# Up projection of a decoder block: one wait per sum of rows, sums in order of use, and a fourth output buffer for two late quads

## The chip, the cores and the metric

The kernel runs on all 8 cores of one Trainium2 chip. Each core works through half of one of four sequences (4096 tokens) by itself; the cores do not wait for each other. The metric is device time in microseconds (us) of the slowest core.

Engines are called PE (TensorE, matmuls; PEld is its weight loading), DVE (VectorE), ACT (ScalarE), POOL (GpSimd) and SP (SyncE, which here only issues transfers).

## What is computed

The part around the change, out of the reference:

```python
h = rmsnorm(x, pre_mlp_norm[l])
u = jnp.square(jax.nn.relu(h @ w_up[l]))      # (tokens, 1024) @ (1024, 4096)
x = x + rmsnorm(u @ w_down[l], post_mlp_norm[l])
```

Ahead of it stand retention, windowed attention and their output projections. Tokens per core are 4096, the width is 1024, the hidden width 4096. Matmuls are in bf16, sums in float32.

## The kernel before

The kernel goes through its 4096 tokens in stages: a prefix, a first and a second stage (attention and its projections), the **up pass** (`h @ w_up`, relu, square) and the **down pass** (`u @ w_down`). The change lies in the up pass, with a few waits at the start of the down pass.

**Tiles.** The up pass takes tokens in 8 groups of 512 and hidden columns in 8 slices of 512. One pair of group g and slice q is a *quad*; there are 64 (`quads[n] = (g, q)`). For each quad the 2x2 block product is made with 7 products instead of 8 (Winograd's form of Strassen's method). The products, numbered 1 to 7, run on PE in the order 4, 5, 6 of the quad before, 1, 2, 3, 7. Each is 8 matmuls of 128x128 weights by 256 columns, all from line L1556. Quad n uses three PSUM banks, 0 to 2 or 3 to 5 in turn.

**Sums of rows.** Products 4, 1, 3, 7 and 6 take their moving operand not from the activations `hT` but from sums and differences of blocks of them, `hb[g % 2][:, v]`, v = 2, 0, 1, 4, 3 in that order. A group has five such sums, made once by DVE (`dve_sums`, L1680) and used in all its quads. `hb` has two buffers, so the sums of group g are made while group g-1 is being multiplied. The table `hb_at` says in which quad: sum v of groups 3 to 6 in quad 8g-5+v, so that the last one (v = 4) is made in quad 8g-1, right ahead of the group's first quad; group 2 in quads 13 to 15, group 7 in quads 50 to 52. First quads of groups are n = 0, 2, 16, 24, 32, 40, 48 and 53. Ahead of its product 4 PE waits for all five sums:

```python
if q == 0:
    pe.wait_ge(ld_hT[g % 2], 16 * (g // 2 + 1))
    pe.wait_ge(ve_hb, 5 * (g + 1))
```

**What follows a product.** Per quad: ACT copies bank a into `ud` (L1618, `first`); DVE makes ud = ud - bank (L1707), uf (L1715), uf again (L1721), u11 (L1728) and the last uf (L1734); ACT takes relus (L1622, L1626, L1638, L1645) and two of the four squares (L1632), POOL the other two (L1769). In the quads that make sums, L1680 stands on DVE between L1721 and L1728. Product 7 waits for L1715 (`ve_f`), product 6 of the quad before, which runs in the next quad, for the relu L1645 (`ac_r`).

**Output buffers.** The squares go to `uo[n % 3]`, a ring of three. Its two halves are stored to HBM by two transfers of 256 KB (L1605, L1609, `u_store`). Up to quad 51 SP issues them; from quad 52 on (`NU = 52`) ACT does, behind its work for the quad after. A square of quad n waits until both stores of quad n-3 have landed (`st_u[n % 3]`). In the same stretch SP issues loads of the down pass (weights `wv`, L1877, and hidden tiles `uT`, L1881) as PE frees their places.

**Start of the down pass.** PE's products are L1895, 16 matmuls each of 512 columns. DVE's L2004 waits for every store of the up pass, because its output tile overlies the ring; the first group's product 7 waits for L2004.

Of the kernel before, what the change touches and what calls it, by code (L numbers as in the profile page):

```python
# [13 lines left out]
NT = 32  # L14
# [70 lines left out]
def build():  # L85
# [171 lines left out]
    u12 = sb.ring(2, [128, 512], F32, "u12")  # L257
    uo += sb.ring(2, [128, 2, 2, 512], BF16, "uo")
    assert sb.off <= top - 8192
    uout = sb([128, 7, 512], BF16, "uout")  # L260
    assert sb.off <= top - 4096

# [19 lines left out]
    y12 = sb.ring(2, [128, 512], F32, "y12")  # L282
    y21 = sb.ring(2, [128, 512], F32, "y21")
    assert sb.off == kb(186) and kb(200) <= top - 4096


    ld_ident, ld_gT, ld_sk = sem("ld_ident"), sem("ld_gT"), sem("ld_sk")
# [47 lines left out]
    pe_m, ac_s, ve_d, ve_f, ve_w, ve_m11, ve_m22 = [  # L335
        sem(n) for n in ("pe_m", "ac_s", "ve_d", "ve_f", "ve_w", "ve_m11", "ve_m22")]
    ac_r, ac_q, po_q = sem("ac_r"), sem("ac_q"), sem("po_q")
    st_u = st_xT

    def u_at(i, n):  # L340
        return 16 * len(range(i, NT, 3)) + 32 * n

# [5 lines left out]
    hb_at = {0: ((1, 3), (1, 4)), 13: ((2, 0), (2, 1)), 14: ((2, 2), (2, 3)), 15: ((2, 4),),  # L350
             50: ((7, 0),), 51: ((7, 1), (7, 2)), 52: ((7, 3), (7, 4))}
    hb_at.update({8 * g - 5 + v: ((g, v),) for g in range(3, 7) for v in range(5)})
    pe_at, r_at, q_at = {}, {}, {}
    for n in range(NQ):
        for m, p in ((n, 4), (n, 5), (n - 1, 6), (n, 1), (n, 2), (n, 3), (n, 7)):
# [1194 lines left out]
    def pe_up(pe):  # L1550

        def product(n, p, b, first, rhs):
            q = quads[n][1]
            for t in range(2):
                for k in range(4):
                    ins = pe.matmul(bank[b][:, t * 256:(t + 1) * 256], lhsT=wu[q][:, p - 1, k, t * 128:(t + 1) * 128],  # L1556
                                    rhs=rhs(k), start=(first and t == 0 and k == 0), stop=(t == 1 and k == 3),
                                    skip_group_check=not first)
            ins.then_inc(pe_m, 1)

        def sum6(n):
            pe.wait_ge(ac_r, r_at[n, 12])
            x = hb[quads[n][0] % 2]
            product(n, 6, 3 * (n % 2) + 1, False, lambda k: x[:, 3, k, :])

        for n in range(NQ):
            g, q = quads[n]
            a = 3 * (n % 2)
            x, y = hb[g % 2], hT[g % 2]
            if g == 0:  # L1570
                pe.wait_ge(ld_wt[q], 16)
            if q == 0:
                pe.wait_ge(ld_hT[g % 2], 16 * (g // 2 + 1))
                pe.wait_ge(ve_hb, 5 * (g + 1))
            if n == 0:
                pe.wait_ge(ac_sgr, 4 * NG)
                pe.wait_ge(ac_sgs, 4 * NG)
                pe.wait_ge(ve_t1, 4 * NG)
            elif n == 1:
                pe.wait_ge(ve_t2, 4 * NG)  # L1580
                pe.wait_ge(ve_btmp, 2 * (NT - 1))
            else:
                pe.wait_ge(ac_r, r_at[n - 2, 21])
            product(n, 4, a, True, lambda k: x[:, 2, k, :])
            if n >= 2:
                pe.wait_ge(ve_m22, n - 1)
            product(n, 5, a + 1, True, lambda k: y[:, 4 + k, 256:512])
            if n >= 1:
                sum6(n - 1)
            if n >= 2:  # L1590
                pe.wait_ge(ve_m11, n - 1)
            product(n, 1, a + 2, True, lambda k: x[:, 0, k, :])
            pe.wait_ge(ac_s, n + 1)
            product(n, 2, a, False, lambda k: y[:, k, 0:256])
            pe.wait_ge(ve_d, n + 1)
            product(n, 3, a + 1, False, lambda k: x[:, 1, k, :])
            pe.wait_ge(ve_f, n + 1)
            product(n, 7, a + 2, False, lambda k: x[:, 4, k, :])
        sum6(NQ - 1)

    def u_store(e, n):
        g, q = quads[n]
        e.wait_ge(ac_q, 2 * n + 1)
        e.wait_ge(po_q, q_at[n, 11])
        e.dma_start(out=u_d[2 * g][:, q, :], in_=uo[n % 3][:, 0].rearrange("p i f -> p (i f)")  # L1605
                    ).then_inc(st_u[n % 3], 16)
        e.wait_ge(ac_q, 2 * n + 2)
        e.wait_ge(po_q, q_at[n, 22])
        e.dma_start(out=u_d[2 * g + 1][:, q, :], in_=uo[n % 3][:, 1].rearrange("p i f -> p (i f)")  # L1609
                    ).then_inc(st_u[n % 3], 16)  # L1610

    def act_up(act):

        def first(n):
            act.wait_ge(pe_m, pe_at[n, 4])
            if n >= 2:
                act.wait_ge(ve_m11, n - 1)
            act.copy(out=ud[n % 2][:], in_=bank[3 * (n % 2)][:]).then_inc(ac_s, 1)  # L1618

        def relu11(n):  # L1620
            act.wait_ge(ve_m11, n + 1)
            act.activation(out=u11[n % 2][:], in_=u11[n % 2][:], func=AF.Relu).then_inc(ac_r, 1)  # L1622

        def relu22(n):
            act.wait_ge(ve_m22, n + 1)
            act.activation(out=uf[n % 2][:], in_=uf[n % 2][:], func=AF.Relu).then_inc(ac_r, 1)  # L1626

        def square(n, p, src, k, f):
            act.wait_ge(ac_r, r_at[n, p])
            if n >= 3:  # L1630
                act.wait_ge(st_u[n % 3], u_at(n % 3, n // 3))
            act.activation(out=uo[n % 3][:, k, f, :], in_=src[n % 2][:], func=AF.Square).then_inc(ac_q, 1)  # L1632

        def relu21(n):
            act.wait_ge(ve_w, n + 1)
            if n >= 2:
                act.wait_ge(ac_q, 2 * (n - 2) + 1)
            act.activation(out=u21[n % 2][:], in_=bank[3 * (n % 2)][:], func=AF.Relu).then_inc(ac_r, 1)  # L1638
            square(n, 21, u21, 0, 1)

        def relu12(n):
            act.wait_ge(pe_m, pe_at[n, 3])
            if n >= 2:
                act.wait_ge(ac_q, 2 * (n - 2) + 2)
            act.activation(out=u12[n % 2][:], in_=bank[3 * (n % 2) + 1][:], func=AF.Relu).then_inc(ac_r, 1)  # L1645
            square(n, 12, u12, 1, 0)

        act.wait_ge(ve_x1, 2 * (NT - 2))
        for n in range(NQ):
            if n == 1:  # L1650
                act.wait_ge(ve_x1, 2 * NT)
            if n == 2:
                act.wait_ge(st_x1[1], 16 * (NT // 4))
            first(n)
            if n >= 1:
                relu11(n - 1)
                relu22(n - 1)
            relu21(n)
            relu12(n)
            if n == 0 or n == 1:  # L1660
                act_x1(act, NT - 2 + n)
            if n == 2 or n == 4:
                load_wu(act, 5 + n // 2)
            if n > NU:
                u_store(act, n - 1)
        relu11(NQ - 1)
        relu22(NQ - 1)
        u_store(act, NQ - 1)

    def dve_sums(dve, g, v):  # L1670

        y = hT[g % 2]
        b11, b12, b21, b22 = y[:, 0:4, 0:256], y[:, 0:4, 256:512], y[:, 4:8, 0:256], y[:, 4:8, 256:512]
        a, b, op = ((b11, b22, ALU.add), (b12, b22, ALU.subtract), (b21, b11, ALU.subtract), (b11, b12, ALU.add),
                    (b21, b22, ALU.add))[v]
        if v == 0:
            dve.wait_ge(ld_hT[g % 2], 16 * (g // 2 + 1))
            if g >= 2:
                dve.wait_ge(pe_m, pe_at[last[g - 2], 6])
        dve.tensor_tensor(out=hb[g % 2][:, v], in0=a, in1=b, op=op).then_inc(ve_hb, 1)  # L1680

    def dve_u_sums(dve, g, p):
# [10 lines left out]
        if g >= 1:  # L1693
            dve.wait_ge(pe_m, pe_at[NQ + g - 1, p])
        elif p in (5, 1):
            dve.wait_ge(pe_m, pe_at[NQ - 6, 6])
        else:
            dve.wait_ge(pe_m, pe_at[NQ - 1, 6])
            dve.wait_ge(ac_q, 2 * NQ)
# [63 lines left out]
    def pool_up(pool):  # L1763

        def square(n, src, k):

            if n >= 3:
                pool.wait_ge(st_u[n % 3], u_at(n % 3, n // 3))
            pool.tensor_tensor(out=uo[n % 3][:, k, k, :], in0=src[n % 2][:], in1=src[n % 2][:], op=ALU.mult  # L1769
                               ).then_inc(po_q, 1)  # L1770

        def square11(n):
# [41 lines left out]
    def sp_up(sp):  # L1814
# [54 lines left out]
        sp.wait_ge(pe_m, pe_at[NQ - 1, 6])  # L1869
        sp_wv(sp, 7, 1)  # L1870
        sp_u(sp, 1)
        for i in range(3):
            sp.wait_ge(st_u[i], u_at(i, len(range(i, NQ, 3))))
        sp_cx(sp, 0)

    def sp_wv(sp, p, hf):
# [48 lines left out]
    def act_down(act):  # L1925

        def first(g):
            act.wait_ge(pe_m, pe_at[NQ + g, 4])
            if g >= 2:
                act.wait_ge(ve_m11, NQ + g - 1)  # L1930
            elif g == 0:
                act.wait_ge(pe_m, pe_at[NQ - 1, 6])
            act.copy(out=yd[g % 2][:], in_=bank[3 * (g % 2)][:]).then_inc(ac_s, 1)

        def square(src, g, n, col):
# [23 lines left out]
    def dve_down(dve):  # L1959
# [19 lines left out]
        for g in range(NG):  # L1979
# [19 lines left out]
            if g == 0:  # L1999
                dve.wait_ge(po_q, 2 * NQ)  # L2000
                dve.wait_ge(ac_q, 2 * NQ)
                for i in range(3):
                    dve.wait_ge(st_u[i], u_at(i, len(range(i, NQ, 3))))
            dve.tensor_tensor(out=yf[g % 2][:], in0=bank[a + 2][:], in1=yd[g % 2][:], op=ALU.add).then_inc(ve_f, 1)  # L2004
            if 0 < g and g + 1 < NG:
                dve_u_sums(dve, g + 1, 5)
# [158 lines left out]
```

## Time and profile before

| what | value |
|---|---|
| time of the kernel, median of 3 runs | 2001.54 us (1998.11 to 2006.95) |
| profiled execution, span of its slowest core (core 7) | 2001.2 us |
| spans of the 8 cores in it | 1991.5 to 2001.2 us |
| PE busy | 1940.2 us, 97% of the span |
| up pass, first to last matmul on core 7 | 1191.2 to 1601.0 us |

The profiled execution has no time of its own beside its spans; that of its slowest core is 0.3 us below the median of the runs. A row of a timeline gives start and duration in us, engine, line, operation, output and inputs, and in square brackets the idle time of the engine just before and what ended it.

### The profile page before, as it was taken

To read this page: it belongs to the slowest core of one execution; us is meant where nothing else is said; L and a number is where in the kernel's file an instruction comes from. 1 tells how busy PE (TensorE), PEld (TensorE's weight loads), DVE (VectorE), ACT (ScalarE), POOL (GpSimd) and SP (SyncE) were. 2 spreads that over 40 slices of the span, in tenths; PEclk is the share of its full clock that TensorE was granted. 3 is DMA by queue.
4 is the path that set the end of the run, shared out by engine and by line. 5 is a ranking of instruction groups with operands and counts; after the bars stand their busy time and mean duration, and the time that the engine had idled before them with its cause. 6 is when DMAs were issued, how large, how long until landed. Compare 5 with 4: busy or idle time off the path is not lost.

```text
span 2001.2 us, 49713 instructions; the slowest of 8 cores (1991.5 to 2001.2 us)
## 1 busy us (share of the span) xinstructions
PE 1940.2 (97%) x16428; PEld 1366.1 (68%) x16428; DVE 1182.2 (59%) x2283; ACT 838.6 (42%) x1820; POOL 786.3 (39%) x1008
## 2 busy tenths in 40 slices
PE   6998999999999999999999999999999999999997
PEld 3556667677777787787877878888888744444443
DVE  4875777777777634444443455666665555555553
ACT  4544555555555423233232336666666511111111
POOL 3403544444442245455522223666663222222221
PEclk9999999999999999999999999999999999999999
DMA  9959898988878996988446547566666874444441
GB/s 173 203 101 164 198 207 196 206 200 199 189 190 157 168 244 171 249 210 205 143 139 170 115 159 242 169 185 185 188 187 197 276 276 169 170 178 169 169 178 64
DMA packets 343578, 368.00 MB, mean 184 GB/s; under 512 B 214816, under 2 KB 269216, under 8 KB 338464
## 3 DMA queue, kind: packets, MB, share of 16 engines
q1 hardware_dynamic: 323712, 324.96, 59.2%
q0 software_dynamic: 15296, 22.55, 8.0%
q10 hardware_dynamic: 4320, 17.30, 2.6%
q8 instruction: 138, 2.26, 0.5%
q14 instruction: 112, 0.92, 0.2%
HBM read 210.87 MB, written 125.83 MB: 168 GB/s over the span
## 4 chain that ended last, share of the span: by engine, by line
PE 81%; DMA 6%; DVE 4%; issue 4%; ACT 3%; SPq 1%; POOL 0%; DVEq 0%; ACTq 0%; POOLq 0%
PE bank L1895 19%; PE bank L1556 12%; PE bank L1217 11%; PE bank L601 10%; PE bank L1210 8%; PE bank L595 7%; PE bank L1272 5%; DMA PTs<-P 2%; PE bank L403 2%; PE bank L413 2%; DMA xb<-xprev 1%; DMA u_s<-uo 1%; DVE uf L1715 1%; ACT P L824 1%; PE bank L720 1%
## 5 line engine op out<-in xcount | busy, mean ns | idle before, releaser
L1556 PE MATMUL bank<-hb,wu 128*128 128x256 bf16 x2560 | 303.7, 272 | 10.7 <-DVE hb L1680 4.6
L1895 PE MATMUL bank<-wv,uc 128*128 128x512 bf16 x1280 | 281.5, 379 | 0.3 <-issue 0.3
L1556 PEld LDWEIGHTS bank<-hb,wu 128*128 128x128 bf16 x2560 | 246.5, 98 | 49.1 <-issue 18.9
L601 PE MATMUL bank<-winA,xT 128*128 128x512 bf16 (+1 forms) x1288 | 247.7, 347 | 1.3 <-issue 1.3
L1217 PE MATMUL bank<-xTg,wg 128*128 128x256 bf16 x2048 | 235.3, 273 | 0.0
L1895 PEld LDWEIGHTS bank<-wv,uc 128*128 128x128 bf16 x1280 | 125.2, 98 | 151.5 <-issue 0.7
L1217 PEld LDWEIGHTS bank<-xTg,wg 128*128 128x128 bf16 x2048 | 200.6, 98 | 27.2
L595 PE MATMUL bank<-xT,winA 128*128 128x128 bf16 x3336 | 202.4, 219 | 1.7 <-DMA xT<-xs 1.7
L595 PEld LDWEIGHTS bank<-xT,winA 128*128 128x128 bf16 x3336 | 189.2, 98 | 9.1 <-issue 1.8
L601 PEld LDWEIGHTS bank<-winA,xT 128*128 128x128 bf16 x1288 | 114.0, 98 | 109.2 <-issue 3.0
L1419 POOL TENSOR_TENSOR mT<-t,t 128x512 bf16<-128x512 f32 x64 | 81.2, 1269 | 193.9 <-DVE t L1378 193.9
L1556 PE MATMUL bank<-hT,wu 128*128 128x256 bf16 x1024 | 132.7, 272 | 1.3 <-ACT ud L1618 1.0
L2037 POOL TENSOR_TENSOR dss<-dss 128x1 f32<-128x1 f32 x32 | 13.5, 423 | 292.6 <-ACT junk L1940 292.6
L824 ACT ACTIVATE P<-bank,nm 128x256 bf16<-128x256 f32 x256 | 105.5, 471 | 47.4 <-DVE nm L918 44.7
L1769 POOL TENSOR_TENSOR uo<-u 128x512 bf16<-128x512 f32 x64 | 68.5, 1070 | 142.8 <-ACT u L1622 142.8
L1210 PE MATMUL bank<-retTg,wro 128*128 128x256 bf16 x1024 | 122.2, 272 | 0.1
L1895 PE MATMUL bank<-wv,uT 128*128 128x512 bf16 x512 | 115.7, 379 | 0.0
L1272 PE MATMUL bank<-wo,mT 128*128 128x512 bf16 x512 | 113.3, 379 | 1.1 <-POOL mT L1419 1.1
L1707 DVE TENSOR_TENSOR ud<-ud,bank 128x512 f32<-128x512 f32 x64 | 44.0, 687 | 115.4 <-ACT ud L1618 95.1
L1375 DVE TENSOR_TENSOR t<-bank,sgr 128x512 f32<-128x512 f32 x64 | 44.2, 691 | 112.6 <-PE bank L1210 112.3
L918 DVE CUSTOM_DVE_ANT_0 bank<-bank,bias,nsink 128x256 f32<-128x256 f32 x256 | 108.7, 487 | 1.6 <-PE bank L691 1.5
L1556 PEld LDWEIGHTS bank<-hT,wu 128*128 128x128 bf16 x1024 | 99.3, 98 | 15.1 <-issue 3.8
(139 smaller groups left out, 3272.1 us busy)
## 6 DMA issues: line engine op xcount, KB each, us to landing
uT<-u_s SPq DMA_DIRECT2D x16, 2048.0 KB, 8.9
u_s<-uo SPq DMA_DIRECT2D x104, 256.0 KB, 3.4
xin<-x SPq DMA_DIRECT2D x32, 512.0 KB, 5.6
xres<-x SPq DMA_DIRECT2D x32, 512.0 KB, 5.6
out<-xres SPq DMA_DIRECT2D x32, 512.0 KB, 3.7
cx<-out SPq DMA_DIRECT2D x16, 1024.0 KB, 4.9
out<-cx SPq DMA_DIRECT2D x32, 512.0 KB, 2.9
wv<-wv_s SPq DMA_DIRECT2D x14, 1024.0 KB, 9.6
```

What stands on the lines that cost most here:

```text
L595: ins = pe.matmul(bank[b][:, t * 128:(t + 1) * 128], lhsT=lhs(k), rhs=xT[c % 3][:, k, :], start=(k == 0), stop=(k == 7))
L601: ins = pe.matmul(bank[b][:, off:off + n], lhsT=xT[c % 3][:, k, :], rhs=winA[:, k, c0:c0 + n], start=(k == 0), stop=(k == 7))
L824: ins = act.activation(out=P[:, half, g * 2 + r, :], in_=bank[(6 if half == 0 else 4) + g][:, r * 256:(r + 1) * 256], func=AF.Exp, scale=- ...
L918: dve.tensor_tensor_reduce(out=s, in0=s, in1=bias[:, h, :], scale=1.0, scalar=nsink[:, h:h + 1], op0=ALU.add, op1=ALU.min, accum_out=nm[c ...
L1210: ins = pe.matmul(bank[b][:, t * 256:(t + 1) * 256], lhsT=w[:, k, c0 + t * 128:c0 + (t + 1) * 128], rhs=src[:, k, :], start=(k == 0), stop ...
L1217: ins = pe.matmul(bank[b][:, t * 256:(t + 1) * 256].rearrange("p (c t) -> p c t", c=2), lhsT=wg[:, k, c0 + t * 128:c0 + (t + 1) * 128], rh ...
L1272: ins = pe.matmul(bank[4 + 2 * cc + ct][:], lhsT=mT[g % 2][:, dt, cc * 128:(cc + 1) * 128], rhs=wo[:, dt, ct * 512:(ct + 1) * 512], start= ...
L1375: dve.tensor_tensor(out=t1[n % 2][:], in0=bank[2][:], in1=sgr[n % 2][:], op=ALU.mult).then_inc(ve_t1, 1)
L1419: pool.tensor_tensor(out=mT[g % 2][:, 2 * j:2 * j + 2, :].rearrange("p k t -> p (k t)"), in0=t1[n % 2][:], in1=t2[n % 2][:], op=ALU.add).t ...
L1556: ins = pe.matmul(bank[b][:, t * 256:(t + 1) * 256], lhsT=wu[q][:, p - 1, k, t * 128:(t + 1) * 128], rhs=rhs(k), start=(first and t == 0 a ...
L1769: pool.tensor_tensor(out=uo[n % 3][:, k, k, :], in0=src[n % 2][:], in1=src[n % 2][:], op=ALU.mult).then_inc(po_q, 1)
L1895: ins = pe.matmul(bank[b][:], lhsT=lhs(k // 2, k % 2), rhs=wv[p][k // 8][:, k % 8, :], start=(first and k == 0), stop=(k == 15), skip_grou ...
```

## The change

1. **One wait per sum.** PE waits ahead of each product of a group's first quad for the one sum that this product reads, instead of for all five ahead of product 4.
2. **Order of the sums.** `dve_sums` now takes a place i and makes sum `sum_order[i]`, with the order 2, 0, 1, 4, 3. The places in `hb_at` stay as they were.
3. **Ring.** A fourth output buffer, `uo3`, of two halves of 2 KB per partition at places that are free late in the pass (one was used by the staging tile `uin`). Quads 54 and 58 write to it. From quad 54 the buffers go 3, 0, 1, 2, 3, 0, 1, 2, 0, 1, so that quads 55 to 61 wait for stores of four quads earlier, and quads 62 and 63 as before for those of three earlier. The waits on stores follow, in the down pass too, with a semaphore `st_u3` more.

```diff
+    uo.append([sb.at(kb(o), [128, 2, 512], BF16, "uo3")[:] for o in (54, 198)])
...
+    sum_order = (2, 0, 1, 4, 3)
+    first_of = {g: min(n for n in range(NQ) if quads[n][0] == g) for g in range(8)}
+
+    def hb_ready(g, v):
+        return 5 * g + sum_order.index(v) + 1
+
+    ub = [n % 3 for n in range(54)] + [3, 0, 1, 2, 3, 0, 1, 2, 0, 1]
+    u_no = [ub[:n + 1].count(ub[n]) for n in range(NQ)]
...
         def sum6(n):
+            g = quads[n][0]
+            if n == first_of[g]:
+                pe.wait_ge(ve_hb, hb_ready(g, 3))
             pe.wait_ge(ac_r, r_at[n, 12])
...
-            if q == 0:
+            new = n == first_of[g]
+            if new:
                 pe.wait_ge(ld_hT[g % 2], 16 * (g // 2 + 1))
-                pe.wait_ge(ve_hb, 5 * (g + 1))
+                pe.wait_ge(ve_hb, hb_ready(g, 2))
...
+            if new:
+                pe.wait_ge(ve_hb, hb_ready(g, 0))
             product(n, 1, a + 2, True, lambda k: x[:, 0, k, :])
...
+            if new:
+                pe.wait_ge(ve_hb, hb_ready(g, 1))
             product(n, 3, a + 1, False, lambda k: x[:, 1, k, :])
             pe.wait_ge(ve_f, n + 1)
+            if new:
+                pe.wait_ge(ve_hb, hb_ready(g, 4))
             product(n, 7, a + 2, False, lambda k: x[:, 4, k, :])
...
         def square(n, p, src, k, f):
             act.wait_ge(ac_r, r_at[n, p])
-            if n >= 3:
-                act.wait_ge(st_u[n % 3], u_at(n % 3, n // 3))
-            act.activation(out=uo[n % 3][:, k, f, :], in_=src[n % 2][:], func=AF.Square).then_inc(ac_q, 1)
+            if u_no[n] >= 2:
+                act.wait_ge(st_u[ub[n]], u_at(ub[n], u_no[n] - 1))
+            elif ub[n] == 3:
+                act.wait_ge(po_wp, 7 * 32)
+                act.wait_ge(ve_h, NT)
+            act.activation(out=uo[ub[n]][k][:, f, :], in_=src[n % 2][:], func=AF.Square).then_inc(ac_q, 1)
...
-    def dve_sums(dve, g, v):
-
+    def dve_sums(dve, g, i):
+
+        v = sum_order[i]
...
-        if v == 0:
+        if i == 0:
```

How it stands on the engines. First PE at the start of group 2 (quad 16). Of each product the first matmul is shown; seven more without a wait follow each. `hb_139_182` is the buffer of the new group's sums, `hb_148_191` that of the old group. Before:

```order
L1556 MATMUL bank0<-hb_139_182,wu_135_178 128x256 [waits ld_hT0,ve_hb,ac_r]
...
L1556 MATMUL bank2<-hb_139_182,wu_135_178 128x256 [waits ve_m11]
...
L1556 MATMUL bank1<-hb_139_182,wu_135_178 128x256 [waits ve_d]
...
L1556 MATMUL bank2<-hb_139_182,wu_135_178 128x256 [waits ve_f]
...
L1556 MATMUL bank1<-hb_139_182,wu_135_178 128x256 [waits ac_r]
```

The same products after the change:

```order
L1566 MATMUL bank0<-hb_139_182,wu_135_178 128x256 [waits ld_hT0,ve_hb,ac_r]
...
L1566 MATMUL bank2<-hb_139_182,wu_135_178 128x256 [waits ve_m11,ve_hb]
...
L1566 MATMUL bank1<-hb_139_182,wu_135_178 128x256 [waits ve_d,ve_hb]
...
L1566 MATMUL bank2<-hb_139_182,wu_135_178 128x256 [waits ve_f,ve_hb]
...
L1566 MATMUL bank1<-hb_139_182,wu_135_178 128x256 [waits ve_hb,ac_r]
```

No matmul has moved. The wait on `ve_hb` of the first row is now for one sum instead of five, and products 1, 3, 7 and 6 have one each.

Then ACT at quad 59, where it squares, stores for quad 58 and starts on quad 60. Before:

```order
L1638 ACTIVATE u21_163_206<-bank3 128x512 [waits ve_w,ac_q]
L1632 ACTIVATE uo_167_210<-u21_163_206 128x512 [waits ac_r,st_xTu2]
L1645 ACTIVATE u12_165_208<-bank4 128x512 [waits pe_m,ac_q]
L1632 ACTIVATE uo_167_210<-u12_165_208 128x512 [waits ac_r,st_xTu2]
L1605 DMA u_s<-uo_166_209 128x1024 [waits ac_q,po_q]
L1609 DMA u_s<-uo_166_209 128x1024 [waits ac_q,po_q]
L1618 COPY ud_156_199<-bank0 128x512 [waits pe_m,ve_m11]
```

After:

```order
L1661 ACTIVATE u21_163_206<-bank3 128x512 [waits ve_w,ac_q]
L1655 ACTIVATE uo_155_198<-u21_163_206 128x512 [waits ac_r,st_xTu0]
L1668 ACTIVATE u12_165_208<-bank4 128x512 [waits pe_m,ac_q]
L1655 ACTIVATE uo_155_198<-u12_165_208 128x512 [waits ac_r,st_xTu0]
L1625 DMA u_s<-uo3_202_245 128x1024 [waits ac_q,po_q]
L1629 DMA u_s<-uo3_203_246 128x1024 [waits ac_q,po_q]
L1638 COPY ud_156_199<-bank0 128x512 [waits pe_m,ve_m11]
```

The order is the same. The squares of quad 59 go to buffer 0, last stored for quad 55, instead of buffer 2, last stored for quad 56; the stores of quad 58 come out of the new buffer.

## Rows read from the trace of the kernel before

**Rows 1.** The page: span, and busy time of PE (share, instructions).

```profile
span 2001.2 us, 49713 instructions; the slowest of 8 cores (1991.5 to 2001.2 us)
PE 1940.2 (97%) x16428; PEld 1366.1 (68%) x16428; DVE 1182.2 (59%) x2283; ACT 838.6 (42%) x1820; POOL 786.3 (39%) x1008
```

**Rows 2.** Busy times, down pass: length, five engines, granted clock, DMA share, GB/s.

```profile
1640.00:1800.00 160.00, 160.00 (x743) 72.53 (x742) 86.48 (x106) 23.86 (x63) 35.51 (x56) 1.00 0.48 179
```

**Rows 3.** PE's waits, 1190 to 1606 us: total, times, longest.

```profile
PE bank L1556 <- DVE hb L1680: 4.6, 6, 1.1
PE bank L1556 <- ACT u L1645: 3.5, 3, 1.8
```

**Rows 4.** Timeline, quads 0 and 1: products back to back.

```profile
1191.21 1.04 PE L1556 MATMUL bank<-hb,wu 128*128 128x256 bf16 x8
1192.08 1.04 PE L1556 MATMUL bank<-hT,wu 128*128 128x256 bf16 x8
...
1202.99 1.91 PE L1556 MATMUL bank<-hb,wu 128*128 128x256 bf16 x16 [0.15 <-DVE uf L1715]
```

**Rows 5.** Timeline, end of quad 15 and start of quad 16.

```profile
1290.31 1.20 DVE L1680 TENSOR_TENSOR hb<-hT 128x1024 bf16<-128x1024 bf16 x1
...
1291.43 0.68 DVE L1728 TENSOR_TENSOR u<-bank,ud 128x512 f32<-128x512 f32 x1
...
1291.76 1.03 PE L1556 MATMUL bank<-hb,wu 128*128 128x256 bf16 x8 [0.77 <-DVE hb L1680]
...
1293.82 0.69 DVE L1707 TENSOR_TENSOR ud<-ud,bank 128x512 f32<-128x512 f32 x1 [1.71 <-PE bank L1556]
```

**Rows 6.** Timeline of DVE, quads 50 to 53 (L1715 once per quad).

```profile
1507.48 0.69 DVE L1715 TENSOR_TENSOR uf<-bank,ud 128x512 f32<-128x512 f32 x1
...
1513.60 0.68 DVE L1715 TENSOR_TENSOR uf<-bank,ud 128x512 f32<-128x512 f32 x1
1515.00 1.80 DVE L1680 TENSOR_TENSOR hb<-hT 128x1024 bf16<-128x1024 bf16 x2
1519.72 0.68 DVE L1715 TENSOR_TENSOR uf<-bank,ud 128x512 f32<-128x512 f32 x1
...
1527.06 0.69 DVE L1715 TENSOR_TENSOR uf<-bank,ud 128x512 f32<-128x512 f32 x1 [0.25 <-PE bank L1556]
```

**Rows 7.** ACT's waits for stores, 1500 to 1610 us: core 7, core 3.

```profile
ACT uo L1632 <- DMA u_s<-uo: 2.0, 2, 1.5
...
ACT uo L1632 <- DMA u_s<-uo: 5.5, 3, 2.6
```


**Rows 8.** Timeline of DVE, quads 58, 59 and 60.

```profile
1561.68 0.68 DVE L1715 TENSOR_TENSOR uf<-bank,ud 128x512 f32<-128x512 f32 x1
1568.37 0.68 DVE L1715 TENSOR_TENSOR uf<-bank,ud 128x512 f32<-128x512 f32 x1
1576.41 0.68 DVE L1715 TENSOR_TENSOR uf<-bank,ud 128x512 f32<-128x512 f32 x1
```

**Rows 9.** Chain of waits and timeline at quads 57 and 59.

```profile
1559.08 12.94 DMA u_s<-uo
...
1557.22 0.63 ACT L1632 ACTIVATE uo<-u 128x512 bf16<-128x512 f32 x1 [0.52 <-DMA u_s<-uo]
...
1572.10 0.63 ACT L1632 ACTIVATE uo<-u 128x512 bf16<-128x512 f32 x1 [1.51 <-DMA u_s<-uo]
```

**Rows 10.** Landing of stores on core 3; POOL's last use of `uin`, core 7.

```profile
DMA to landing us min/median/max: 2.1/5.2/15.0
...
1498.13 1.16 POOL L1790 CAST uout<-uin 128x512 bf16<-128x512 f32 x2
```

**Rows 11.** Timeline, start of the down pass.

```profile
1606.19 0.33 ACTq L1609 DMA_DIRECT2D u_s<-uo  x1
...
1617.71 0.69 DVE L2004 TENSOR_TENSOR f<-bank,f 128x512 f32<-128x512 f32 x1 [8.78 <-DMA u_s<-uo]
...
1618.76 7.07 PE L1895 MATMUL bank<-wv,uc 128*128 128x512 bf16 x32 [0.26 <-issue]
```

More of the change, by code:

```diff
@@ L259, in build @@
     assert sb.off <= top - 8192
+    uo = [[t[:, 0], t[:, 1]] for t in uo]
     uout = sb([128, 7, 512], BF16, "uout")
@@ L337, in build @@
     ac_r, ac_q, po_q = sem("ac_r"), sem("ac_q"), sem("po_q")
-    st_u = st_xT
+    st_u = st_xT + [sem("st_u3")]
     def u_at(i, n):
-        return 16 * len(range(i, NT, 3)) + 32 * n
+        return (16 * len(range(i, NT, 3)) if i < 3 else 0) + 32 * n
     NQ = 64
@@ L1604, in u_store @@
         e.wait_ge(po_q, q_at[n, 11])
-        e.dma_start(out=u_d[2 * g][:, q, :], in_=uo[n % 3][:, 0].rearrange("p i f -> p (i f)")
-                    ).then_inc(st_u[n % 3], 16)
+        e.dma_start(out=u_d[2 * g][:, q, :], in_=uo[ub[n]][0].rearrange("p i f -> p (i f)")
+                    ).then_inc(st_u[ub[n]], 16)
         e.wait_ge(ac_q, 2 * n + 2)
         e.wait_ge(po_q, q_at[n, 22])
-        e.dma_start(out=u_d[2 * g + 1][:, q, :], in_=uo[n % 3][:, 1].rearrange("p i f -> p (i f)")
-                    ).then_inc(st_u[n % 3], 16)
+        e.dma_start(out=u_d[2 * g + 1][:, q, :], in_=uo[ub[n]][1].rearrange("p i f -> p (i f)")
+                    ).then_inc(st_u[ub[n]], 16)
     def act_up(act):
@@ L1696, in dve_u_sums @@
             dve.wait_ge(pe_m, pe_at[NQ - 6, 6])
+            if p == 1:
+                dve.wait_ge(st_u[3], u_at(3, ub.count(3)))
         else:
@@ L1765, in square @@
         def square(n, src, k):
-            if n >= 3:
-                pool.wait_ge(st_u[n % 3], u_at(n % 3, n // 3))
-            pool.tensor_tensor(out=uo[n % 3][:, k, k, :], in0=src[n % 2][:], in1=src[n % 2][:], op=ALU.mult
+            if u_no[n] >= 2:
+                pool.wait_ge(st_u[ub[n]], u_at(ub[n], u_no[n] - 1))
+            elif ub[n] == 3:
+                pool.wait_ge(ve_h, NT)
+            pool.tensor_tensor(out=uo[ub[n]][k][:, k, :], in0=src[n % 2][:], in1=src[n % 2][:], op=ALU.mult
                                ).then_inc(po_q, 1)
@@ L1871, in sp_up @@
         sp_u(sp, 1)
-        for i in range(3):
-            sp.wait_ge(st_u[i], u_at(i, len(range(i, NQ, 3))))
+        for i in range(4):
+            sp.wait_ge(st_u[i], u_at(i, ub.count(i)))
         sp_cx(sp, 0)
@@ L1932, in first @@
                 act.wait_ge(pe_m, pe_at[NQ - 1, 6])
+            elif g == 1:
+                act.wait_ge(st_u[3], u_at(3, ub.count(3)))
             act.copy(out=yd[g % 2][:], in_=bank[3 * (g % 2)][:]).then_inc(ac_s, 1)
@@ L2001, in dve_down @@
                 dve.wait_ge(ac_q, 2 * NQ)
-                for i in range(3):
-                    dve.wait_ge(st_u[i], u_at(i, len(range(i, NQ, 3))))
+                for i in range(4):
+                    dve.wait_ge(st_u[i], u_at(i, ub.count(i)))
             dve.tensor_tensor(out=yf[g % 2][:], in0=bank[a + 2][:], in1=yd[g % 2][:], op=ALU.add).then_inc(ve_f, 1)
```

## The prediction

> **What bounds the kernel now.** I read the page first. PE is busy 1940.2 of 2001.2 us, 97% [rows 1]; what can be won without taking matmuls away is time in which PE stands still. Then PE's waits in the up pass, which say who ended them: 4.6 us in 6 waits for a sum of rows (`hb`, L1680), and 3.5 us in 3 waits for the relu L1645 that product 6 needs [rows 3]. Then the timeline at one place of each kind, to see what else is late there, and the stretches of the down pass, to see if time won earlier reaches the end. From 1640 to 1800 us PE is busy 160.00 of 160 at a granted clock of 1.00, its upper level of 2.4 GHz [rows 2], so whatever moves the entry of the down pass moves the end by as much. The 6 waits for sums are one at each of the group starts 16, 24, 32, 40, 48 and 53.
>
> **Part 1, one wait per sum.** What does one of these waits cost? Products that follow each other without a gap start 0.87 us apart (1192.08 less 1191.21), while each is shown busy for 1.04 us [rows 4]. The idle time in front of a product therefore leaves out 0.17 us of what PE loses. The six waits cost 4.6 + 6 x 0.17 = 5.6 us. One of them can be checked by the distance of L1715 in neighbouring quads: 6.12 us from quad 50 to 51 and from 51 to 52, 7.34 us from 52 to 53 [rows 6], so 1.22 us; by the other way it is the longest wait, 1.1 + 0.17 = 1.27 us.
>
> What becomes of the waits? In the new order product 4 needs the sum that DVE makes first, five quads ahead in groups 3 to 6 and three ahead in groups 2 and 7. Product 1 needs the second, product 3 the third, product 7 the fourth. The fourth is made one quad ahead; in group 7, whose last two sums both stand in quad 52, it is the former of the two. The fifth, still made right ahead of the group's first quad, is needed by product 6, which runs in the quad behind: more than 6 us later. At quad 16 the last sum starts at 1290.31 and takes 1.20 us, then L1728 runs, and PE's product 4 starts at 1291.76 [rows 5]. Afterwards it starts 0.94 us earlier (0.77 idle + 0.17), at 1290.8.
>
> Is something else late then? PE being earlier, DVE's L1707 is wanted earlier too. DVE had stood idle for 1.71 us ahead of it, waiting for PE [rows 5]; with PE 0.94 us earlier 0.8 us of this are left, so DVE is not late. The strongest sign is that DVE makes sums in quads 50 and 51 as well, two of them in 51 (1.80 us for both), and the quads behind come at the plain distance of 6.12 us [rows 6]. A sum on DVE costs PE nothing unless PE waits for it. Group starts then become quads like these. I take the whole 5.6 us. Bounds: nothing, if a wait takes their place; 5.6 us at most.
>
> **The added waits.** Five waits per group start stand where one stood, four of them on products that had waits already. Where several waits are all met they cost nothing that the trace shows: product 7 of quad 1 and product 4 of quad 2, the latter a group start with waits for `hT`, `hb` and a relu, run as one piece of 16 matmuls in 1.91 us, which is 0.87 + 1.04 [rows 4]. Zero; behind the waiting matmul only PE's own products queue. The order of sums changes no count and no size.
>
> **Part 2, the ring.** Late in the pass ACT's squares wait for stores: 2.0 us in two waits on core 7, 5.5 us in three on core 3 [rows 7]. On core 7 they are 0.52 us in quad 57 and 1.51 us in quad 59; the second ends with the store issued at 1559.08, which took 12.94 us [rows 9]. Behind the square ACT has L1645, for which product 6 waits. Of PE's 3.5 us for L1645 one wait of 1.8 us [rows 3] is the last product 6 of the pass, which nothing is left to cover and the change doesn't touch; 1.7 us are the other two. The distance of L1715 says the same of the larger one: 6.69 us from quad 58 to 59, 8.04 us from 59 to 60 [rows 8], 1.35 us more. I take 1.7 us for the two.
>
> With the fourth buffer quad 57 looks at the stores of quad 53 and quad 59 at those of quad 55, one quad or 6.7 us more of time each. The store that held quad 59 landed at 1572.0 and its buffer is wanted by quad 60, at 1570.6 + 6.7 = 1577.3 less what is won: some 4 us to spare. Even the longest landing of core 3, 15.0 us [rows 10], is shorter than the 11.5 us from issue to need (1559.1 to 1572.1 - 1.5 = 1570.6) plus 6.7 = 18.2 us. So these waits go. Bounds: 0, and on a core like core 3, if PE loses in the proportion of core 7 (1.7 for ACT's 2.0), 5.5 x 1.7 / 2.0 = 4.7 us; core 7 sets the time and had 1.7.
>
> The new waits on ACT and POOL at quad 54 (`po_wp`, `ve_h`) are for work long done: POOL's last use of `uin` starts at 1498.13 [rows 10], five quads before. Those on `st_u3` in the down pass are for stores of quad 58, issued behind ACT's squares of quad 59, the first of which runs at 1572.10 [rows 9]; with some 1.5 us until the issue and a landing of 15.0 us that is 1589. The first instruction that could feel them is a DVE sum behind L1721 of quad 63, not before 1576.41 + 3 x 6.7 = 1596.5 [rows 8]. Zero, with 7 us of cover.
>
> A rule of the Trainium skill speaks against this part: "DMA: Bandwidth & Descriptors", section "Issuing engines are not separate DMA queues", says that transfers run on the same 16 DMA engines and interleave, whichever engine issued them, so ACT's stores share with SP's loads, and another buffer speeds up no store. By that alone the 1.7 us would only move on, and the sum would be 5.6 us.
>
> **Sum.** 5.6 + 1.7 = 7.3 us. Against the profiled execution that is 2001.2 - 7.3 = 1993.9 us. Its span is 0.3 us below the median of the runs, 2001.54; from the median it gives **1994.2 us**, 0.36% less. The three runs spread by 8.9 us, and I take 0.5% as what a measurement of this kernel can tell from no change, so the likeliest result is real but inside that band.
>
> **Rivals.**
> - *The ring gives nothing: 1995.9 us.* The stores come later as PE comes earlier, and the wait of quad 59 turns up at quads 62 and 63, which still reuse a buffer after three quads with 11.5 us. For it: the landing of 12.94 us shows a backlog [rows 9]. Against it: before, quads 62 and 63 reuse at the same distance, and core 7 has only the two waits named. It is this mechanism that the rule above feeds. 2001.5 - 5.6 = 1995.9. Chance 0.14.
> - *A deeper backlog on the slowest core: about 1991.2 us.* Which core waits how long for stores differs from core to core. If a core like core 3 sets the time, 5.6 + 4.7 = 10.3 us go. Against it: core 7 was slowest with the smaller wait. Chance 0.10.
> - *The sums' wait only changes its product: about 1999.8 us.* If product 3 or 7 then waited for DVE, the 5.6 us would stay and the ring alone would give 1.7. For it: DVE is the engine with work in front (L1680, then L1728, at 1291.43). Against it: the 0.8 us left ahead of L1707. Chance 0.07.
> - *Slower, by way of the down pass: 2002 us and more.* L2004 waits for the last store of the pass; it was issued at 1606.19, DVE stood idle 8.78 us for it, and PE already idles 0.26 us at product 7 [rows 11]. All cover is used up, so each further us until the landing is lost on PE one for one. To undo 7.3 us the last landing, some 11.5 us after its issue, would have to take 18.8 us. The longest of core 3 is 15.0 [rows 10], which would cost 3.5 us and leave a gain of 3.8. What queues ahead of this store, the loads of the last quads, is bound to the same quads as before, so nothing drives it there. Chance 0.04.
>
> **From cases to numbers.** My forecast holds 0.65, the four rivals 0.14, 0.10, 0.07 and 0.04. The forecast's own range, from the runs' spread to either side, is 1991 to 1998. The first rival lies within it, and the second needs it stretched to 1989.5; the high end takes in the third, 2000.5. Faster by over 0.5% means under 1991.5: about half of the second rival's chance and the low tail of the forecast, together 0.15. Slower by over 0.5% is over 2011.5: 0.02. Within 0.5%: 0.83.
>
> **What the profile after would show.** In PE's waits the group with DVE `hb` is gone, and the distance of L1715's successor from quad 52 to 53 is 6.1 us. ACT's wait for stores is gone or below 0.5 us, and PE's wait for the relu is 1.8 us in one piece. The up pass, from its first to its last matmul, is 7.3 us shorter, and DVE still waits 8 to 9 us for the last store with PE idle under half a us behind it. I would be wrong if PE waits for `hb` at products 1, 3 or 7, if waits for stores turn up at quads 62 and 63, or if the up pass is shorter but the gap at the down pass's first product 7 has grown.

## The result and the profile after

The changed kernel takes 0.9971 of the time before, 95% interval [0.9964, 0.9979]: 1998.65 us median beside 2004.76 us of the kernel before (22 runs each, medians over all of them). That is 5.8 us less (4.2 to 7.2) at the 2001.5 us from which the forecast started, 0.29%, inside the band of 0.5% to which the forecast gave the chance 0.83. On that footing the time is 1995.7 us, inside the forecast's own range of 1991 to 1998 us. The gain is real and 1.5 us smaller than the 7.3 us of the sum, which lies just outside the interval. In a second set of runs (f1 below) the ratio was 0.9978 [0.9968, 0.9987], 4.4 us less. Some comparisons hold executions in which a die ran at a lower clock; the ratios leave these out, the medians don't.

The page of the kernel after, slowest core 0, beside [rows 1]:

```profile
span 1995.7 us, 49751 instructions; the slowest of 8 cores (1990.1 to 1995.7 us)
PE 1940.6 (97%) x16428; PEld 1366.5 (68%) x16428; DVE 1182.8 (59%) x2283; ACT 837.9 (42%) x1820; POOL 788.2 (39%) x1008
```

Before the change, PE's waits at product 2 for ACT's copy of bank a were these on core 7 (1190 to 1606 us, as [rows 3]):

```profile
PE bank L1556 <- ACT ud L1618: 1.0, 2, 0.6
```

PE's waits from 1180 to 1606 us on core 7 after, to be read beside this and [rows 3] (the matmul line is now L1566, the relu ahead of product 6 L1668, the copy of bank a ahead of product 2 L1638, and L1715 has become L1741):

```profile
PE bank L1566 <- ACT ud L1638: 2.2, 5, 0.7
PE bank L1566 <- ACT u L1668: 2.1, 2, 1.8
PE bank L1566 <- DVE uf L1741: 1.5, 10, 0.2
```

The six waits for sums are gone, and two of the three for the relu have become one of 0.3. New in size is the first row: PE waits at product 2 for ACT's copy, 2.2 us in five waits where there had been 1.0 us in two. The timeline of DVE on core 7 after, quads 50 to 54, beside [rows 6]:

```profile
1500.04 0.68 DVE L1741 TENSOR_TENSOR uf<-bank,ud 128x512 f32<-128x512 f32 x1
...
1506.15 0.68 DVE L1741 TENSOR_TENSOR uf<-bank,ud 128x512 f32<-128x512 f32 x1
...
1512.26 0.69 DVE L1741 TENSOR_TENSOR uf<-bank,ud 128x512 f32<-128x512 f32 x1
...
1518.37 0.68 DVE L1741 TENSOR_TENSOR uf<-bank,ud 128x512 f32<-128x512 f32 x1
...
1526.12 0.68 DVE L1741 TENSOR_TENSOR uf<-bank,ud 128x512 f32<-128x512 f32 x1
```

From quad 52 to 53 it is now 6.11 us, as between all the quads ahead: the group start costs nothing. From 53 to 54 it is 7.75 us, where it had been 7.17 (1527.06 to 1534.23). The timeline of ACT at that place, core 7 after:

```profile
1522.28 0.63 ACT L1655 ACTIVATE uo<-u 128x512 bf16<-128x512 f32 x1
1522.41 0.33 ACTq L1625 DMA_DIRECT2D u_s<-uo  x1
1522.88 1.13 ACTq L1629 DMA_DIRECT2D u_s<-uo  x1
1524.16 0.59 ACT L1638 COPY ud<-bank 128x512 f32<-128x512 f32 x1 [1.25 <-PE bank L1566]
```

and PE behind it:

```profile
1524.89 1.03 PE L1566 MATMUL bank<-hT,wu 128*128 128x256 bf16 x8 [0.70 <-ACT ud L1638]
```

These are ACT's first stores, those of quad 52. The issue of the second takes 1.13 us instead of 0.34. ACT's copy stands behind it, product 2 waits for the copy, and 0.87 us of PE go. Before, the same issue took 0.52 us:

```profile
1531.60 0.52 ACTq L1609 DMA_DIRECT2D u_s<-uo  x1
```

What is different is the distance to SP's first two loads of the down pass, 1 MB each. Before they are issued from 1522.26, 8.9 us ahead of ACT's first store at 1531.13; after, SP's timeline has them here:

```profile
1514.81 0.86 SPq L1905 DMA_DIRECT2D wv<-wv_s  x2
```

That is 7.6 us ahead of 1522.41. The distances are the same on all eight cores, 8.9 us before and 7.6 after. (On core 7 before, the second of the two loads was itself held, 3.25 us for the pair; on the other seven cores before, and on all after, the pair took 0.9 us.) The 1.3 us in between are those won at group start 53: PE and ACT come earlier, the loads, which SP issues behind POOL's squares of quad 51, do not.

Since the slowest core of a run changes, and the up pass begins up to 10 us apart on the cores, I compare **the up pass: from its first to its last matmul, mean over the 8 cores** of the profiled execution. The other columns are times of PE lost ahead of products (start of the product less that of the matmul before it, less 0.109 us), summed over the pass and averaged over the cores (the last product 6 of the pass, 1.9 us before and after, is left out), and how long ACT's sequencer spends on its 24 issues of stores. The last row is a second profile of the same changed kernel.

| kernel | up pass | group starts | product 6, quads 53 on | product 2, quads 53 on | of it quad 54 | quads up to 52, else | ACT's issues |
|---|---|---|---|---|---|---|---|
| before | 410.1 us | 5.3 | 4.1 | 1.7 | 0.27 | 2.8 | 9.1 |
| after | 404.5 us | 0.0 | 2.1 | 3.0 | 0.79 | 3.2 | 10.3 |
| after, again (f1) | 404.3 us | 0.0 | 2.1 | 2.3 | 0.64 | 3.7 | 9.5 |

5.3 us at the group starts and 2.0 at product 6 are won, 1.4 at product 2 and 0.5 in earlier quads are handed back; with the rest (0.1 us) the columns give 5.4 of the 5.6 us by which the pass is shorter. The two profiles of the changed kernel say how far to trust such figures: they differ by 0.2 us in the pass, 0.7 at product 2 and 0.8 in ACT's issues. Of the kernel before there is one profile alone, and its core 3, with 414.1 us, adds 0.6 us to the mean.

### The profile page after: what moved, and what is told of

The parts are those of the page before. It is cut to its first block, busy times and chain, and to the rows that moved or that the text cites. A ratio compares the mean times of both kernels' runs of the same rounds, so it can differ in the third digit from the quotient of the medians.

```text
span 1995.7 us, 49751 instructions; the slowest of 8 cores (1990.1 to 1995.7 us)
## 1 busy us (share of the span) xinstructions
PE 1940.6 (97%) x16428; PEld 1366.5 (68%) x16428; DVE 1182.8 (59%) x2283; ACT 837.9 (42%) x1820; POOL 788.2 (39%) x1008
## 4 chain that ended last, share of the span: by engine, by line
PE 87%; DMA 5%; DVE 2%; issue 2%; ACT 2%; SPq 1%; POOL 1%; ACTq 0%; DVEq 0%; POOLq 0%
PE bank L1923 18%; PE bank L1566 18%; PE bank L1227 11%; PE bank L611 10%; PE bank L1220 8%; PE bank L605 8%; PE bank L1282 5%; DMA PTs<-P 3%; PE bank L413 2%; PE bank L423 2%; DMA xb<-xprev 1%; ACT P L834 1%; PE bank L730 1%; PE bank L701 1%; PE bank L740 1%
## 5 line engine op out<-in xcount | busy, mean ns | idle before, releaser
L1566 PE MATMUL bank<-hb,wu 128*128 128x256 bf16 x2560 | 302.6, 272 | 4.5 <-ACT u L1668 2.1
L1566 PEld LDWEIGHTS bank<-hb,wu 128*128 128x128 bf16 x2560 | 246.1, 98 | 42.7 <-issue 11.7
L1566 PE MATMUL bank<-hT,wu 128*128 128x256 bf16 x1024 | 132.7, 272 | 2.1 <-ACT ud L1638 1.9
L1566 PEld LDWEIGHTS bank<-hT,wu 128*128 128x128 bf16 x1024 | 99.3, 98 | 16.1 <-issue 4.7
L1970 ACT ACTIVATE junk<-bank 128x512 bf16<-128x512 f32 x32 | 19.1, 597 | 214.5 <-DVE y L2041 182.0
```

## The experiments

Theory A: part of what was won comes back because ACT's sequencer is held while it issues stores next to SP's loads, so that the copy behind comes late. Theory B: each part gives its full price, and the shortfall is chance of the runs. Each ratio is against the kernel before, timed beside it. Each up pass is from one profile, so differences of some 0.5 us between kernels say nothing by themselves: with the change's own up pass there are 404.5 (after), 404.3 (f1) and 404.0 us (e9, whose edit acts behind the pass).

**e1: the change without its ring.**

```diff
-    ub = [n % 3 for n in range(54)] + [3, 0, 1, 2, 3, 0, 1, 2, 0, 1]
+    ub = [n % 3 for n in range(64)]
```

(and the waits on `st_u3` gone)

> The change without its ring: one wait per sum and the new order, three output buffers as before. Theory A (what was won at the group starts is partly handed back at the late quads, because ACT's issue of a store is held while SP's loads queue, and ACT's copy and with it product 2 come later): the six waits for sums gone, the up pass 4 to 5 us shorter than before on the mean of the cores, waits of ACT's squares for stores as before (2 to 3 us a core), and PE's waits for the copy of bank a larger than before. Theory B (the shortfall of the whole change is chance of the runs; each part gives its full price): up pass 5.4 us shorter, no wait larger than before. Time: 0.9973 to 0.9980 of before.

Ratio 0.9974 [0.9965, 0.9984]; up pass 405.3 us, 4.8 us less than before. PE's waits on core 7:

```profile
PE bank L1566 <- ACT u L1668: 3.3, 3, 1.8
PE bank L1566 <- DVE uf L1739: 1.7, 11, 0.2
PE bank L1566 <- ACT ud L1638: 1.6, 4, 0.5
```

The group starts are free on all cores (0.0 of 5.3 us), product 2 of quad 54 loses 0.47 us on the mean instead of 0.27, and 0.5 us more are lost in the quads up to 52. Theory A's "4 to 5 us" holds, though 4.8 us lie too near B's 5.4 for one profile to decide between them.

**e2: the ring alone.**

```diff
-    sum_order = (2, 0, 1, 4, 3)
+    sum_order = (0, 1, 2, 3, 4)
...
-                pe.wait_ge(ve_hb, hb_ready(g, 2))
+                pe.wait_ge(ve_hb, 5 * (g + 1))
```

(and the four other waits on `ve_hb` gone)

> The ring of the change alone: PE waits for all five sums ahead of a group as before, sums in the old order. Both theories: the six waits of 4.6 us stay. Theory A: ACT's waits for stores are gone, but its held issues of stores grow, so the up pass is 0 to 1.5 us shorter than before. Theory B: 2.2 us shorter on the mean of the cores. Time: 0.9988 to 1.0000 of before.

Ratio 0.9999 [0.9988, 1.0011]; up pass 408.3 us, 1.8 less. The time can't tell this from nothing, the trace can: on core 7

```profile
PE bank L1566 <- DVE hb L1696: 5.1, 6, 1.1
PE bank L1566 <- ACT u L1660: 3.0, 3, 1.8
```

the waits for sums stand, and ACT waits for no store any more. Here theory A's "0 to 1.5 us" was too low and B's 2.2 a little high: alone, the ring keeps nearly its price, and ACT's issues do not grow (8.8 us against 9.1). Alone the parts give 4.8 + 1.8 = 6.6 us, together 5.6 (5.8 in f1, 6.1 in e9). The difference shows at product 2: it loses 2.0 us in e1 and 1.6 in e2, but 3.0 with both (2.3 in f1, 2.4 in e9). The part at quad 54 is there in e1 already, with PE's gain at group start 53; what comes on top when both parts are in, 0.1 to 0.7 us in later quads, was not traced to a cause.

**e3: the sums in their old order,** each product with a wait of its own.

```diff
-    sum_order = (2, 0, 1, 4, 3)
+    sum_order = (0, 1, 2, 3, 4)
```

> The change with the sums made in the old order 0, 1, 2, 3, 4, each product still waiting for its own sum only. By the trace product 7, which then needs the sum made last, runs some 5.2 us behind product 4, and product 4 had lost only 0.7 to 1.3 us to that sum; so no product should wait, and the time should be that of the whole change, 0.9971 of before. If the order matters, PE waits for sums reappear at products 3 or 7 and some of the 5.6 us with them.

Ratio 0.9972 [0.9962, 0.9981]; up pass 404.3 us. On its slowest core, and on every other, PE has no wait for a sum:

```profile
PE bank L1566 <- ACT u L1668: 2.1, 2, 1.8
PE bank L1566 <- DVE uf L1741: 1.7, 11, 0.2
PE bank L1566 <- ACT ud L1638: 1.3, 3, 0.5
```

The reordering gives nothing. Taking the wait apart is enough, since product 4 then needs the third sum, made two or three quads ahead, and product 7 the last, 5.2 us behind product 4.

**e4: SP's first two loads at quad 50 instead of 53.**

```diff
-            if n == NQ - 11:
+            if n == NQ - 14:
                 sp.wait_ge(st_wp, 16 * 32)
                 sp_wv(sp, 4, 0)
                 sp_wv(sp, 4, 1)
```

> The change with SP's first two loads of the down pass (the weights of its product 4, 2 MB) issued three quads earlier, at quad 50 instead of 53, so that they are done when ACT issues its first store. Theory A: ACT's first pair of issues falls from 1.2 us to 0.67 us on the mean of the cores, the wait at product 2 of quad 54 (0.2 to 1.3 us) goes to under 0.3 us, and the up pass is 0.5 to 0.8 us shorter than with the change; time 0.9968 of before. Theory B: the wait at quad 54 stays as it is.

Ratio 0.9979 [0.9966, 0.9993], not to be told from the change; up pass 403.9 us, 0.5 less, which is within what profiles of one kernel differ by. The timeline of ACT at its first stores, core 7:

```profile
1529.11 0.33 ACTq L1625 DMA_DIRECT2D u_s<-uo  x1
1529.58 0.34 ACTq L1629 DMA_DIRECT2D u_s<-uo  x1
1530.07 0.59 ACT L1638 COPY ud<-bank 128x512 f32<-128x512 f32 x1 [0.46 <-PE bank L1566]
```

0.34 us, and the same on six other cores (0.65 on core 5; on core 4 the loads went out 8.1 us behind ACT's first store instead of ahead of it); the loss at product 2 of quad 54 is 0.12 us on the mean instead of 0.79. That difference is no chance of one profile: with the loads 7.6 us ahead the loss was 0.47 to 0.79 us in five profiles (after, f1, e1, where two cores had 6.1 and 7.0 us, e3 and e9), with 8.9 us 0.27 (before) and 0.10 (e2). Theory A holds at this place: with the loads away from it the issue is not held. Against B this is the clearest of the runs. But it is worth half a us only; over all late quads product 2 still loses 2.3 us in e4, as in f1.

**e5: SP issues the stores of quads 52 to 62,** ACT only those of quad 63. **e6: the same with the early loads of e4.**

```diff
-NU = 52
+NU = 63
```

> The change with SP instead of ACT issuing the stores of quads 52 to 62 as well. With ACT each late quad takes 6.68 us instead of 6.11, PE waiting 0.32 us at product 7, 0.18 us at product 6 and often more at product 2 for ACT's copy. Theory A (ACT's issues, free or held, are what stretches the late quads): those waits go, and the up pass is 5 to 7 us shorter than with the change, 0.9940 to 0.9950 of before. Rival C: SP's issues are held by its own loads (1 to 3 us a pair), so stores come later, ACT's squares wait for stores again even with four buffers, and less than half of the 6 us is left; the down pass's first product 7 could wait longer too.

> As the one before, with SP's first two loads of the down pass issued at quad 50 instead of 53 besides. Theory A: as before or up to 0.7 us shorter, since nothing is held at quad 53 any more. Rival C: again waits for stores, a little fewer at quads 53 to 56. Time 0.9935 to 0.9950 of before.

e5: 0.9938 [0.9920, 0.9956]; e6: 0.9933 [0.9915, 0.9951], in a second set (f2) 0.9939 [0.9927, 0.9951]. The up pass is 396.3 us in both, 8.2 us less than with the change (8.0 and 7.7 by f1's and e9's pass). Part of the expectation was too low: ACT's issues had taken 8.2 us, not the 5 to 7. Three products of each late quad wait for work that stands behind them. From quad 53 on product 2 had lost 3.0 us, product 6 2.1 and product 7, which is in no column of the table, 3.2 (3.1 before the change too); in e5 these are 0.0, 0.3 and 0.0. In f2's timeline of DVE, core 7, quads 58 to 60, to be read beside [rows 8]:

```profile
1546.02 0.68 DVE L1741 TENSOR_TENSOR uf<-bank,ud 128x512 f32<-128x512 f32 x1
1552.13 0.68 DVE L1741 TENSOR_TENSOR uf<-bank,ud 128x512 f32<-128x512 f32 x1
1558.24 0.69 DVE L1741 TENSOR_TENSOR uf<-bank,ud 128x512 f32<-128x512 f32 x1
```

these late quads run at 6.11 us as the earlier ones, where the change has 6.68 and more. Rival C, that SP's own loads hold the stores, shows nothing in the up pass but a wait of 0.3 us for a store on one core each of e5 and e6. The stores' landing shows at the start of the down pass. DVE's wait there and PE's, e6 on core 6:

```profile
1609.19 0.69 DVE L2034 TENSOR_TENSOR f<-bank,f 128x512 f32<-128x512 f32 x1 [10.93 <-DMA u_s<-uo]
```

```profile
1610.25 5.95 PE L1923 MATMUL bank<-wv,uc 128*128 128x512 bf16 x19 [2.42 <-DVE f L2034]
```

The first product 7 loses 1.6 us on the mean of the cores (1.2 in f2), against 0.3 us before and 0.2 us with the change. This is the mechanism of the prediction's fourth rival: a pass that ends 8 us earlier has its last stores still under way.

**e7: SP's stores with the ring of three.** (`NU = 63` in e1.)

> SP issues the late stores, and the ring is the one of three of the kernel before; waits and order of the sums as changed. If the fourth buffer pays only because stores land late, its worth should be larger here, since SP's stores stand behind its loads: ACT's squares wait 3 us or more in all for stores at quads 55 to 61, and the up pass is 2 to 5 us longer than with four buffers and SP's stores. If SP's stores land as early as ACT's, the two differ by under 1 us.

Ratio 0.9958 [0.9940, 0.9975]; up pass 397.5 us, 1.3 us over e5. The expectation of 2 to 5 us was wrong. ACT waits for a store on six of the eight cores, once on each, for 2.6 us at most. On core 3 it is

```profile
ACT uo L1655 <- DMA u_s<-uo: 2.3, 1, 2.3
```

The fourth buffer is worth 0.8 to 1.8 us of the up pass with either issuer (1.8 alone, 0.8 to 1.3 on top of the sums, 1.3 here); the ratios of e7 and e5 can't tell such a difference.

**e8: e6 with DVE's wait split. e9: the change with the same split.** L2034 writes over buffer 2 only; the other buffers lie under tiles that are written later.

```diff
-                for i in range(4):
-                    dve.wait_ge(st_u[i], u_at(i, ub.count(i)))
+                dve.wait_ge(st_u[2], u_at(2, ub.count(2)))
...
+            if g == 0:
+                for i in (0, 1, 3):
+                    dve.wait_ge(st_u[i], u_at(i, ub.count(i)))
             dve.tensor_tensor(out=y21[g % 2][:], in0=bank[a][:], in1=gpml[:, 0:512], op=ALU.mult).then_inc(ve_btmp, 1)
```

> SP's stores and the early loads as in e6, and DVE's wait at the start of the down pass split: ahead of the tile that product 7 needs it waits only for buffer 2, whose last stores are those of quad 61, and for the other three buffers ahead of the tile that lies over them (L2041 in e6). If the last stores of the pass are what holds the down pass's first product 7 (a gap of 1.6 us on the mean of the cores in e6, up to 2.7), that gap goes, product 6 behind it gets 3.4 us more of slack, and the time falls by 1 to 2 us: 0.9920 to 0.9935 of before. If something else lands as late (the weights of product 7), the gap stays.

> The change with the same split of DVE's wait and nothing else: ACT goes on issuing the late stores. There PE's gap at that product is 0 to 0.7 us, so 0.3 us can be won and the time should not be told from that of the change, 0.9971 of before. It says whether the split matters only once the up pass ends earlier than its stores allow.

e8: 0.9952 [0.9923, 0.9982], an interval too wide to place it; e9: 0.9978 [0.9967, 0.9990], as the change (up pass 404.0 us). In e8 the gap at the first product 7 is gone on all eight cores.

**f1, f2, f3: the change, e6 and e8 side by side on one chip.**

> The change itself beside e6 and e8 on one chip, since the runs so far lie in different calls and the slowest core of a run varies by some 5 us from the stages ahead of the up pass. 0.9971 of before, up pass 404.5 us on the mean of the cores.

> e6 again (SP's stores, early loads). From the traces 8.2 us less in the up pass than the change and 1.3 us more gap at the down pass's first product 7: 7 us under the change, 0.9936 of before.

> e8 again (e6 and the split wait). From the traces 1.6 us under e6, or 8 to 9 us under the change: 0.9928 of before. If it is not under e6, the gap that the split took away was not on the path of the slowest core, or the measurement can't tell 1.6 us.

| kernel | ratio | median | up pass |
|---|---|---|---|
| f1, the change | 0.9978 [0.9968, 0.9987] | 1999.05 us | 404.3 us |
| f2, as e6 | 0.9939 [0.9927, 0.9951] | 1990.41 us | 396.3 us |
| f3, as e8 | 0.9937 [0.9925, 0.9949] | 1989.17 us | 396.3 us |

The kernel before had 2002.57 us here. The version with SP's stores takes 7.8 us less than the change (0.0039 of 2002.6), close to the 7 expected. Both are faster than the kernel before and the change; f3 is the fastest by its median, but its lead of 0.4 us by the ratio, against 1.6 expected, is below what these runs can tell. In f3's timeline, core 7, L2033 (e6's L2034) no longer waits for a store. The wait has gone to the tile that lies over the last buffer, L2043, with PE running on:

```profile
1595.52 0.69 DVE L2033 TENSOR_TENSOR f<-bank,f 128x512 f32<-128x512 f32 x1 [3.04 <-PE bank L1923]
...
1598.43 3.62 PE L1923 MATMUL bank<-wv,uT 128*128 128x512 bf16 x16
...
1601.70 0.69 DVE L2043 TENSOR_TENSOR y<-bank,gpml 128x512 f32<-128x512 f32 x1 [2.25 <-DMA u_s<-uo]
...
1601.88 4.48 PE L1923 MATMUL bank<-wv,uc 128*128 128x512 bf16 x20
```

On two of f3's cores (2 and 4) a gap of 0.2 and 1.1 us turned up at the product behind, product 6, so a part of the wait can still return there.

## Why the prediction was right, and where it was short

The up pass became 5.6 us shorter on the mean of the cores, where 7.3 had been forecast for it.

**The waits for sums: right as a mechanism, 5.6 us forecast, 5.3 us gone at the group starts, 4.8 us kept (e1).** None of the five new waits showed anywhere. The question "is something else late then" was asked of DVE's L1707 alone, at a group's start. What came back lies further on: 0.2 us at quad 54, and 0.5 us in earlier quads, 0.2 and 0.3 us ahead of the products 6 that run in quads 21 and 27, on every core of the profile after. They occur with every kernel that has the sums' waits taken apart (3.2 to 3.7 us in that column) and not with the ring alone (2.9). Why just there was not tried.

**The order of the sums: not needed (e3).** The prediction counted on the new order to cover the products; the wait of its own per product does it by itself. The fourth sum had also more cover than the prediction gave it: by `hb_at` it is made two quads ahead in groups 2 to 6, and one only in group 7.

**The ring: this is the step that was mis-sized, 1.7 us forecast, 0.8 us on top of the sums (405.3 to 404.5; 1.0 and 1.3 by f1 and e9).** The waits for stores went on all cores, also at quads 62 and 63, so the first rival's mechanism did not occur; that its 5.6 us saved are near the measured 5.8 is luck. With the waits 2.0 us at product 6 went, as much as forecast and a little more. The missing term is the issue itself: the prediction priced ACT's stores by when they land and gave their issue no term. It took 9.1 us of ACT in all before, and 10.3, 9.5 and 9.6 us in three profiles with the change's up pass (after, f1, e9), and ACT's copy and PE's product 2 stand right behind (1.7 us lost before, 2.3 to 3.0 in those three). Moving the loads away took the loss at quad 54 from 0.79 to 0.12 us (e4), and taking the issues off ACT removed it altogether (e5).

**The rule of the Trainium skill** that was set against the ring ("DMA: Bandwidth & Descriptors", section "Issuing engines are not separate DMA queues") says that transfers interleave on the same engines whoever issued them. By it the 1.7 us would only have moved on, as waits for stores; no trace of the change has such a wait. The section's other half says that issuing on several engines saves only the sequencer's time to initiate. That time is what counts here: with ACT on PE's path, taking 22 of its 24 issues away was worth 8.2 us of the up pass.

**The added waits and those on `st_u3`: nothing,** as forecast. **The start of the down pass:** DVE waits 8.3 us for the last store on core 7 after, as before (8.8), and PE loses 0.2 us there on the mean against 0.3, so that rival stayed away. It came with e6, once the pass had become 8 us shorter.

## What to carry to other kernels

Ahead of a compute engine's next instruction on PE's path, an issue of a transfer is work, and loads that another engine issued shortly before can make it longer: give it to an engine that nobody waits for, or keep it away from large loads. A wait for a whole set of producers is worth splitting by consumer before anything is reordered. And after each gain, look for the next thing that keeps its old time: here SP's loads did, and at the end the last stores.

## What the runs showed of the hardware

**An issue of a store by ACT took from 0.33 to 2.4 us.** The first of a pair always took 0.33 us, the second anything from 0.33 up (2.41 us in f1, core 6, for quad 52). The longest in the profile after, core 4, for the stores of quad 55:

```profile
1540.61 0.33 ACTq L1625 DMA_DIRECT2D u_s<-uo  x1
1541.08 2.09 ACTq L1629 DMA_DIRECT2D u_s<-uo  x1
1543.32 0.58 ACT L1638 COPY ud<-bank 128x512 f32<-128x512 f32 x1 [2.20 <-PE bank L1566]
```

The Trainium skill ("Perfetto Trace Analysis", section "DMA Instruction — HWDGE (DVE, Sync)") has the profiled span of such an issue contain a wait for the lock on the descriptor generator and the generating itself. A hold inside the span is what the long ones look like. But on core 7 SP's last issue had ended at 1515.7, 7 us before the held one at 1522.9, so it did not wait there for an issue of SP's in progress; what held it is open.

**PE's clock fell after an idle stretch of 2.4 us, and stayed up after one of 2.9 us.** In e6, core 6, PE stood idle for 2.42 us ahead of 1610.25. The stretches from there (length, busy times, granted clock, DMA share, GB/s):

```profile
1609.00:1610.00 1.00, 0.00 (x0) 0.00 (x0) 0.70 (x2) 0.00 (x0) 0.00 (x0) 1.00 0.00 0
1610.00:1611.00 1.00, 0.75 (x4) 0.42 (x5) 1.00 (x2) 0.00 (x0) 0.00 (x0) 0.95 0.83 61
1611.00:1612.00 1.00, 1.00 (x4) 0.32 (x3) 0.88 (x2) 0.63 (x2) 0.00 (x0) 0.50 0.54 123
1612.00:1613.00 1.00, 1.00 (x4) 0.30 (x2) 0.00 (x0) 0.75 (x3) 0.00 (x0) 0.50 0.98 352
1613.00:1614.00 1.00, 1.00 (x4) 0.45 (x3) 0.00 (x0) 0.00 (x0) 0.00 (x0) 0.50 1.02 356
```

For some 3 us the granted clock is 0.50, 1.2 GHz, the lower of the two levels; by an estimate from these rows the idle stretch so costs about 1.5 us more than itself. It was seen on core 2 of the same execution too (2.51 us idle), not on the cores with shorter gaps there, of 0.6 to 1.9 us. The length of the gap does not decide it alone. In e5 core 1 stood idle for 2.93 us at the same product, until 1608.85, and kept its clock:

```profile
1608.00:1610.00 2.00, 1.15 (x6) 0.59 (x7) 1.90 (x4) 0.03 (x1) 0.00 (x0) 1.00 0.57 98
1610.00:1612.00 2.00, 2.00 (x11) 0.90 (x10) 0.48 (x1) 1.35 (x4) 0.00 (x0) 1.00 0.95 311
```

And ahead of the last product 6 of the up pass, where PE idles 1.8 us on every core before and after, the granted clock fell on a few cores only (core 4 before, core 1 after). Where the split wait of e8 takes away a gap behind which the clock would have fallen, it saves more than the gap.
